# A modulation product moved into two FFN loops, its sums over partitions made by accumulating transfers

### What is the reference?

```python
def first_block(x, ...):                       # x: (1, 256, 1024)
    h = x
    for layer in range(2):
        hn = rms_norm(h, mix_norm[layer])
        h = h + (hybrid_ab_mixer(hn, ...) if layer == 0 else rwkv7_time_mix(hn, ...))
        h = h + swiglu(rms_norm(h, ffn_norm[layer]), ...)   # hidden 2816
    return rms_norm(h, final_norm)

def second_block(x, c, ...):
    c_act = jax.nn.silu(c)                     # (1, 1024)
    mod = c_act @ w_ada[0] + b_ada[0]          # (1, 6144)
    shift1, scale1, gate1, shift2, scale2, gate2 = split(mod, 6)
    h = rms_norm(x, g_pre_mix) * (1.0 + scale1) + shift1
    y = token_mixer(h, ...)                    # glu, conv, attention, gates
    x = x + gate1 * rms_norm(y, g_post_mix)
    h = rms_norm(x, g_pre_mlp) * (1.0 + scale2) + shift2
    y = jnp.square(jax.nn.relu(h @ w_mlp_in)) @ w_mlp_out
    return x + gate2 * rms_norm(y, g_post_mlp)
```

### Which lines change?

Half of the blocks of `w_ada` (shift1, scale1, shift2) are now accumulated in ffn0, six instructions in each of eight of its steps, the other half (scale2 and the gates) in ffn1 in the same manner. A block is 128 x 4 x 512, so the instructions are 96 of 512 columns and no longer 192 of 256. The accumulator of each half is stored to DRAM (1.5 MB), and seven transfers from DRAM to DRAM, each adding one half of the rows to the other, sum over the partitions. The columns are read back by transfers of single elements. The gate rows are scaled as columns, written back and loaded by broadcast. TensorE's sums over partitions go; in the first glu 12 and 8 matmuls of 128x128 on the identity stand where the two bursts of 16 stood. ScalarE and VectorE wait for the first store after ffn0.

```diff
+            def columns_in(md, n, m_, order, name="mod_in"):
+                pool.dma_start(modc[:, m_ * KT:(m_ + 1) * KT], md[0, n * D:(n + 1) * D].rearrange(order, p=P), allow_slow_non_contiguous=True)                    .then_inc(S(name), 16)
+            def partition_sums(md, acc, name):
+                pool.dma_start(md, acc).then_inc(S(name + "_stored"), 16)
+                pool.wait_ge(S(name + "_stored"), B(name + "_stored") + 16)
+                rows = md.rearrange("p (a n) -> p a n", n=D)
+                for i in range(7):
+                    m = P >> (i + 1)
+                    pool.dma_start(rows[0:m], rows[m:2 * m], accum_op=ALU.add, max_dma_last_dim=4 * D).then_inc(S(name + "_tree"), 16)
+                    pool.wait_ge(S(name + "_tree"), B(name + "_tree") + 16 * (i + 1))
+            pool.wait_ge(S("ffn0.gl"), B("ffn0.gl") + 1)
+            pool.wait_ge(S("acc_zero"), B("acc_zero") + 2)
+            load_bias(ADA_PARTS[0:3])
+            for j in range(3):
+                load_ada(j)
+            for j in range(3, NADA_EARLY):
+                load_next_ada(j)
+            pool.wait_ge(S("ada_step"), 4 * NADA_EARLY)
+            partition_sums(ada_md, wide[:, 0:3 * D], "ada")
...
+            pool.wait_ge(S("ada_step"), 4 * NADA)
+            partition_sums(gate_md, wide[:, 0:3 * D], "gate")
+            for n, m_ in enumerate(ADA_PARTS[3:6]):
+                columns_in(gate_md, n, m_, "(p k) -> p k" if n else "(k p) -> p k", "mod_in_2")
+            pool.wait_ge(S("gates"), B("gates") + 2)
...
+            for n, dst in ((1, GB1(W)), (2, side[:, :])):
+                pool.dma_start(dst, gate_md[0, n * D:(n + 1) * D].partition_broadcast(P)).then_inc(S("gate_in"), 16)
...
-                pe.wait_ge(S("ada_step"), B("ada_step") + 8 * NADA)
-                pe.wait_ge(S("ffn1.add"), B("ffn1.add") + 2)
-                modulation_columns((0, 1), 0)
+                spin(7, 12)
                 tile_transposes("pre", 0)
-                modulation_columns((3, 4), 1)
                 s0, s1 = arrive(("glu", 0, 0)), plan.at["glu", 0, 1][0]
+                spin(7, 8)
...
-            linear("glu", "pre.xl", 4, c0=1, free=glu_free, after={(1, 0): turn_u(0), (1, 1): gate_rows, (2, 0): turn_u(1), (3, 0): turn_u(2)})
+            linear("glu", "pre.xl", 4, c0=1, free=glu_free, after={(1, 0): turn_u(0), (2, 0): turn_u(1), (3, 0): turn_u(2)})
...
+            act.wait_ge(S("ada_stored"), B("ada_stored") + 16)
             for t, k in ((0, 1), (1, 0)):
                 act.wait_ge(S("mix1.T"), B("mix1.T") + 2 * t + k + 1)
...
-                v.wait_ge(S("mod_T"), B("mod_T") + n + 1)
-                link(v.tensor_copy(modc[:, m_ * KT:(m_ + 2) * KT], ps[:, n, m_ * KT:(m_ + 2) * KT]))
+                name = ("mod_in", "mod_in_2")[n]
+                v.wait_ge(S(name), B(name) + 48)
...
-            ffn_loop("ffn1", u_, (5, 7, 3, 5), before_gl=lambda: split(("glu", 0, 0)))
+            ffn_loop("ffn1", u_, RIDE1, before_gl=lambda: split(("glu", 0, 0)))
...
+            v.wait_ge(S("gate_stored"), B("gate_stored") + 16)
             v.memset(upad[:, :, 0:CK - 1], 0.0)
...
-                for n, dst in enumerate((gb1, gb2)):
-                    for b in range(2):
-                        o = slice(b * 512, (b + 1) * 512)
-                        v.tensor_tensor(dst[:, o], ps[:, 4 + 2 * n + b, :], W(6, n * D + b * 512, 512), ALU.mult).then_inc(S("gates"), 1)
+                for n, m_ in enumerate((2, 5)):
+                    o = modc[:, m_ * KT:(m_ + 1) * KT]
+                    v.tensor_tensor(o, o, gpost[:, n * KT:(n + 1) * KT], ALU.mult).then_inc(S("gates"), 1)
...
+RIDE0 = [0] * 2 + [6] * 8 + [0]
+RIDE1 = [6] * 8 + [0] * 3
```

More of the change, by code:

```diff
@@ L122 @@
     "dma_5": (("x_first", 16), ("sgu_gain", 16), ("inverse_stored", 32)),
+    "dma_6": (("ada_stored", 16), ("ada_tree", 112), ("mod_in", 48), ("gate_stored", 16), ("gate_tree", 112), ("mod_in_2", 48),
+              ("gate_back", 32), ("gate_in", 32)),
     "pool_1": (("ones", 1), ("fold", 16)),
@@ L127 @@
     "pe_3": (("mix0.T", 4), ("ffn1.T", 4)),
-    "pe_4": (("spatial", 2), ("mod_T", 2)),
+    "pe_4": (("spatial", 2),),
     "pe_5": (("pooled_T", 2), ("pre.T", 4)),
-    "pe_6": (("yb_T", 2), ("gates_T", 1)),
+    "pe_6": (("yb_T", 2),),
     "pe_7": (("ya_T", 2), ("u_T", 4)),
@@ L176 @@
     "act_34": (("wkv.hc", 4), ("post1.sq", 4)),
-    "act_35": (("acc_zero", 3), ("post1.std", 2)),
+    "act_35": (("acc_zero", 4), ("post1.std", 2)),
     "act_36": (("gate_out", 4), ("pre2.sq", 2)),
@@ L194 @@
     "dve_16": (("mix1.hT", 8), ("glu", 8)),
-    "dve_17": (("mix1.hn", 4), ("gates", 4)),
+    "dve_17": (("mix1.hn", 4), ("gates", 2)),
     "dve_18": (("mixed", 8), ("fin.rs", 1), ("lat_rs", 1)),
@@ L403, in build @@
         ccol, unused, first = sm(8), sm(1), sm(1)
-        modc = sm(48)
+        modc, gpost = sm(48), sm(16)
         left, left_eps = sm(4), sm(4)
@@ L677, in build, with ada_raw @@
         ada_src = A["w_ada_2"][0].rearrange("(p k) n -> p k n", k=KT)
-        NADA = 6 * D // 256
-        ada_raw = [W3(w, KT) for w in (7, 9, 3, 4)]
-        ada_acc = wide[:, 0:6 * D]
+        ada_loaded = [S(f"ada{i}") for i in range(3)]
+        def ada_raw(j):
+            return W3((7, 2, 3)[j % 3] if j < NADA_EARLY else (7, 9, 3)[j % 3], 4)
+        ada_md, gate_md = [nc.dram_tensor(n, (P, 3 * D), F32).ap() for n in ("ada_sums", "gate_sums")]
         @block.gpsimd
@@ L698, in load_ada, with load_next_ada, load_bias @@
             def load_ada(j):
-                for b in range(2):
-                    n0 = ADA_AT(2 * j + b)
-                    pool.dma_start(ada_raw[2 * (j % 2) + b], ada_src[:, :, n0:n0 + 256])\
-                        .then_inc(S(f"ada{2 * (j % 2) + b}"), 16)
+                n0, _, k = ADA_PLACE(j)
+                pool.dma_start(ada_raw(j), ada_src[:, 4 * k:4 * k + 4, n0:n0 + 512]).then_inc(ada_loaded[j % 3], 16)
+            def load_next_ada(j):
+                pool.wait_ge(S("ada_step"), 8 * ((j - 3) // 2) + 7 + (j - 3) % 2)
+                load_ada(j)
+            def load_bias(parts):
+                for n, m_ in enumerate(parts):
+                    pool.dma_start(wide[0:1, n * D:(n + 1) * D], A["b_ada_2"][:, m_ * D:(m_ + 1) * D]).then_inc(S("acc_bias"), 16)
+            def columns_in(md, n, m_, order, name="mod_in"):
+                pool.dma_start(modc[:, m_ * KT:(m_ + 1) * KT], md[0, n * D:(n + 1) * D].rearrange(order, p=P), allow_slow_non_contiguous=True)                    .then_inc(S(name), 16)
+            def partition_sums(md, acc, name):
+                n = acc.shape[1]
+                pool.dma_start(md, acc).then_inc(S(name + "_stored"), 16)
[5 more added lines that the diff above has]
+                    pool.wait_ge(S(name + "_tree"), B(name + "_tree") + 16 * (i + 1))
+            pool.wait_ge(S("wst_masked"), B("wst_masked") + 1)
+            pool.wait_ge(S("ffn0.gl"), B("ffn0.gl") + 1)
+            pool.wait_ge(S("acc_zero"), B("acc_zero") + 2)
+            load_bias(ADA_PARTS[0:3])
+            for j in range(3):
+                load_ada(j)
+            for j in range(3, NADA_EARLY):
+                load_next_ada(j)
+            pool.wait_ge(S("ada_step"), 4 * NADA_EARLY)
+            partition_sums(ada_md, wide[:, 0:3 * D], "ada")
+            for n, m_ in enumerate(ADA_PARTS[0:3]):
+                columns_in(ada_md, n, m_, "(k p) -> p k")
             vv = W3(6, NT)
-            pool.wait_ge(S("wst_masked"), B("wst_masked") + 1)
             pool.wait_ge(S("scaled"), B("scaled") + 16)
@@ L756, in _ @@
             pool.wait_ge(S("y_gated"), B("y_gated") + 2)
[L757 to L762, removed]
-                load_ada(j)
+            for j in range(NADA_EARLY, NADA_EARLY + 3):
+                load_ada(j)
+            pool.wait_ge(S("acc_zero"), B("acc_zero") + 4)
+            load_bias(ADA_PARTS[3:6])
+            for j in range(NADA_EARLY + 3, NADA):
+                load_next_ada(j)
+            pool.wait_ge(S("ada_step"), 4 * NADA)
[3 more added lines that the diff above has]
+            pool.wait_ge(S("gates"), B("gates") + 2)
+            for n, m_ in ((1, 2), (2, 5)):
+                pool.dma_start(gate_md[0, n * D:(n + 1) * D].rearrange("(p k) -> p k", p=P), modc[:, m_ * KT:(m_ + 1) * KT]).then_inc(S("gate_back"), 16)
+            pool.wait_ge(S("gate_back"), B("gate_back") + 32)
+            for n, dst in ((1, GB1(W)), (2, side[:, :])):
+                pool.dma_start(dst, gate_md[0, n * D:(n + 1) * D].partition_broadcast(P)).then_inc(S("gate_in"), 16)
         @block.tensor
@@ L1550, in turns @@
                 def turns():
-                    if c:
-                        pe.wait_ge(S("gates"), B("gates") + 4)
                     pe.wait_ge(S("glu"), B("glu") + 2 * (c + 1))
@@ L2040, in _, with zeros @@
             act.wait_ge(S("ffn0.rs"), B("ffn0.rs") + 1)
+            def zeros(i):
```

(81 more changed lines are left out.)

### Where does the old version spend its time?

How to read it: one execution, slowest core, us unless ns; L and a number is a source line. 1 busy time by engine, 2 the same in 40 slices (tenths; PEclk the granted TensorE clock), 3 DMA queues, 4 the chain that set the end, 5 groups by cost and what they waited for, 6 DMA issues and landing times.

```text
span 1101.8 us, 18585 instructions
## 1 busy us (share of the span) xinstructions
PE 1076.2 (98%) x7422; PEld 906.7 (82%) x7422; DVE 814.3 (74%) x1163; ACT 550.6 (50%) x682; POOL 49.7 (5%) x58
## 2 busy tenths in 40 slices
PE   9999999999999998999999999999999999999997
PEld 8888888888778777777788888898967888999996
DVE  5665544538689788788999987999997877555554
ACT  6545543436455545553343556375545665444443
POOL 0000000000000441001111000000000000000000
PEclk9999999999999999999999999999999999999999
DMA  9695556453344321969999954374621553565632
GB/s 317 224 273 190 171 172 227 153 192 115 115 153 139 76 54 54 315 213 326 362 330 357 311 188 153 105 230 132 221 78 39 191 191 115 178 204 163 217 117 112
DMA packets 138413, 205.85 MB, mean 187 GB/s; under 512 B 19608, under 2 KB 95661, under 8 KB 138350
## 3 DMA queue, kind: packets, MB, share of 16 engines
q1 hardware_dynamic: 128996, 177.94, 49.6%
q0 software_dynamic: 6560, 25.19, 6.6%
q10 hardware_dynamic: 2794, 1.84, 0.5%
HBM read 202.33 MB, written 1.57 MB: 185 GB/s over the span
## 4 chain that ended last, share of the span: by engine, by line
PE 79%; DVE 13%; DMA 3%; ACT 3%; issue 2%; SPq 0%; POOL 0%; DVEq 0%; ACTq 0%
PE ps L769 22%; PE ps L771 22%; PE ps L770 22%; DVE wl L2594 3%; PE ps L1243 2%; PE ps L995 2%; DMA raw<-in_ffn_w_up 1%; PE ps L1683 1%; DVE wide L3386 1%; DVE wide L2708 1%; PE ps L846 1%; ACT wh L1806 1%; PE ps L1511 1%; PE ps L1180 1%; PE ps L1665 1%
## 5 line engine op out<-in xcount | busy, mean ns | idle before, releaser
L2594 DVE TENSOR_TENSOR wl<-raw,wh 128x2048 fp32r<-128x2048 f32 (+2 forms) x154 | 345.1, 2246 | 84.8 <-ACT wh L1806 84.5
L769 PE MATMUL ps<-wh,xh 128*128 128x512 f32 (+3 forms) x856 | 335.3, 392 | 4.2 <-DVE wl L2594 1.8
L771 PE MATMUL ps<-wl,xh 128*128 128x512 f32 (+3 forms) x856 | 328.3, 384 | 0.0
L770 PE MATMUL ps<-wh,xl 128*128 128x512 f32 (+3 forms) x856 | 327.8, 383 | 0.0
L1806 ACT ACTIVATE wh<-raw 128x2048 fp32r<-128x2048 f32 (+2 forms) x154 | 286.9, 1878 | 50.0 <-PE ps L771 28.4
L769 PEld LDWEIGHTS ps<-wh,xh 128*128 128x128 f32 x856 | 160.9, 188 | 38.5 <-DVE wl L2594 3.8
L771 PEld LDWEIGHTS ps<-wl,xh 128*128 128x128 f32 x856 | 160.8, 188 | 31.6
L770 PEld LDWEIGHTS ps<-wh,xl 128*128 128x128 f32 x856 | 161.0, 188 | 30.2 <-issue 1.0
L769 PE MATMUL ps<-wh,gh 128*128 128x512 f32 x288 | 112.8, 392 | 1.9 <-issue 1.1
L770 PE MATMUL ps<-wh,gl 128*128 128x512 f32 x288 | 112.3, 390 | 0.0
L771 PE MATMUL ps<-wl,gh 128*128 128x512 f32 x288 | 112.1, 389 | 0.0
(11 more groups left out here) (452 smaller groups left out, 1286.0 us busy)
## 6 DMA issues: line engine op xcount, KB each, us to landing
wide<-in_w_ada POOLq DMA_DIRECT2D x24, 1024.0 KB, 9.9
raw<-in_ffn_w_gate SPq DMA_DIRECT2D x44, 512.0 KB, 4.6
raw<-in_ffn_w_up SPq DMA_DIRECT2D x44, 512.0 KB, 5.6
raw<-in_ffn_w_down SPq DMA_DIRECT2D x22, 1024.0 KB, 5.2
raw<-in_w_mlp_in SPq DMA_DIRECT2D x16, 1024.0 KB, 7.1
raw<-in_w_mlp_out SPq DMA_DIRECT2D x16, 1024.0 KB, 4.9
raw<-in_w_in SPq DMA_DIRECT2D x16, 512.0 KB, 4.9
raw<-in_w_in SPq DMA_DIRECT2D x8, 1024.0 KB, 5.3
```

The lines of the kernel that those rows point to most:

```text
L769: pe.matmul(o, lh, rh, start=start, stop=False)
L770: pe.matmul(o, ll, rh, start=False, stop=False)
L771: return pe.matmul(o, lh, rl, start=False, stop=stop)
L2594: v.tensor_tensor(wl[:, s, 0:width], raw[:, s, 0:width], f32(wh[:, s, 0:width]), ALU.subtract).then_inc(lo_ready[s], 1)
```

### How long did it take before?

| | us |
|---|---|
| median of 3 runs | 1103.56 (1101.98 to 1103.9) |
| span of the profiled execution | 1101.8 |
| TensorE busy | 1076.2 (98%) |
| VectorE busy | 814.3 (74%) |
| ScalarE busy | 550.6 (50%) |
| GpSimd busy | 49.7 (5%) |

### Did it help?

Run time went up by 1.1%.

The changed kernel takes 1115.69 us (median of 5 runs, 1112.57 to 1117.01) against 1103.56 us, a ratio of 1.0114 with a 95% interval of 1.0098 to 1.013: slower by 12 us, where 1098 us were forecast.

A forecast was written before the change was run, and what follows sets the result against it. TensorE was taken to bound the kernel wherever the change acts. Gains of 3.43 us (gate rows), about 1.8 us (second burst) and 2 us (ffn1) made 7.2 us; less about 1.7 us, this gave 1098.0 us, range 1094.0 to 1102.5.

The forecast's parts named there:

- takes the other half for nothing: In ffn0: the added half of the modulation work, some 36 us of VectorE time and 100 GB/s, costs 0 us.
- to gain 2 us from losing half of the work: In ffn1: with half the blocks it falls back from 162.9 us to ffn0's pace of 160.9, 2 us gained.
- The strongest way to a slower kernel: ffn0 loses 2 us to transfers; store, tree and reads delay the mixer some 6 us: 1106 us; slower 0.10.
- 3.43 us (gate rows): Within the glu: the gate rows leave TensorE's queue, 3.43 us gained.
- 1.8 us (second burst of matmuls against ones): At the glu's start: 16 fp32 matmuls, 3.57 us, become 8, 1.8 us, which leaves about 1.8 us gained.
- both bursts: At the glu's start: 3.57 us each become 2.7 and 1.8 us; first saving hidden, second leaves about 1.8 us.
- The 1.7 us taken off for a nearly full VectorE: After the glu starts: a faster TensorE runs into VectorE, nearly full with the convolution taps; about 1.7 us less gain.

### Why was the prediction wrong?

**The main cause.** The changed kernel is slower because VectorE stands still in the midst of eight FFN steps, 55.8 us in all, for a block of `w_ada` whose load (8.7 us) went out only about 1 us earlier. The subtractions that make the low parts of TensorE's weights stand behind these waits in VectorE's program, and TensorE runs dry in five places, 12.4 us in all. Two blocks are used as a pair, in eight instructions. With shares that end where a pair ends (eight instructions in each of six steps of an FFN, in place of six in each of eight), no such wait is left and the kernel takes 1100.5 us in place of 1115.7. With the same shares shifted by two instructions ten waits return, and it takes 1114.2 us. With shares of 4 and 8 in the very steps that carried six each, so that pairs end where shares end, it takes 1098.6 us. The Trainium skill says in "PSUM — Partial Sum Buffer", section "Engine vs sequencer instructions", that the queues of ScalarE, VectorE and GpSimd are strictly first in, first out; this trace agrees: the two weight splits behind the wait began at 153.72, after the load had landed at 151.1.

**The step that failed** was that ffn0, the first FFN, "takes the other half for nothing": it was put at 0 us and cost 14.2 us (175.1 us against 160.9). Of these, 10.0 us go when the shares end with the pairs (165.1 us), and 3.3 us when the clearings of the accumulator are set apart as well (161.8 us), so that 0.9 us stay for all the added work and traffic. The step added busy times and mean rates: some 36 us of VectorE work to 82.45 in 161, and 100 GB/s to 191. Both sums were about right (an instruction of 512 columns takes 0.745 us, and was put at 0.74; in ffn0 VectorE was busy for 113 us, and the transfers moved 255 GB/s over the longer stage), and said nothing about when each block comes. In the kernel before the same wait was almost absent, 0.2 us in all. There four buffers held two whole pairs, and a step's instructions stood in four places of it and not in one; no run tells these two apart, and none tried a fourth buffer. The diff showed three buffers, the condition for each load and six instructions a step against eight a pair; counting them forward for four steps would have shown two steps whose next block can't be there. The same blind spot hit ffn1, the second FFN, which was to gain 2 us from losing half of the work: it grew from 162.9 to 168.3 us.

**The clearings of the accumulator on ScalarE** (two of 1.86 us behind ffn0's first step) did not appear in the sum at all, which puts them at nothing without a reason. Together they leave TensorE idle for 2.4 us at once; set one step apart, with the modulation steps moved back too, the kernel took 1097.3 us in place of 1100.5 with both together. ScalarE was busy for only 73 of 161 us in ffn0 before, again an average that hid a place without room.

**The strongest way to a slower kernel** was sought in the transfers: contention, the store, and the tree behind ffn0. That way wasn't taken. With all of that traffic in place and only the shares changed to eight in six steps, ffn0 took 165.1 us and, with the clearings apart, 161.8 us, against 160.9 before. The stretch between the FFNs, in which the first tree and its reads run, is 1.3 us longer in both than before; whether the tree is the reason was not tested.

**What was right.** The terms that were forecast as gains came, nearly in their sizes. Behind ffn1 the changed kernel is 5.3 us shorter (446.6 us against 451.9; 446.4 to 447.8 in its four variants), where 3.43 us (gate rows) and 1.8 us (second burst of matmuls against ones) were forecast. From ffn1's last subtraction to the glu's first matmul with its weights it is 1.2 us shorter (13.1 us against 14.3), which is what both bursts give: TensorE now waits 0.47 and 0.57 us for VectorE behind them, so part of the second saving is hidden too. The gate rows give 3.4 us; the remaining 0.6 us come further on. The 1.7 us taken off for a nearly full VectorE were not lost. ffn1 together with the stretch ahead of it, 394.8 us before, is 392.7 us without the waits (eight instructions in each of six steps), 2.1 us less, where 2 us were forecast; ffn1 alone is 3.4 us shorter and the stretch 1.3 us longer, so that this match is in part luck. The version without waits and with the clearings apart has a span of 1095.2 us, 6.6 us under the one of before, and a ratio of 0.9943 (0.9925 to 0.9961): the sum of 7.2 less 1.7 us fits that kernel, not the one that was to be predicted, and it fits because ffn0's 0.9 us and the smaller gain of the bursts are made up for by the 1.7 us that were not lost.

**Open.** How the loss is shared between idle time and the lower clock that followed is known for ffn0 alone. Against the kernel with eight instructions in six steps, which has the same clearings and the same clock of 0.89 at their place, ffn0 is 10.0 us longer: 7.2 us more idle time, and 2.8 us more busy time for the same 730 matmuls. With those shares shifted by two instructions the clock stayed at 1.00 behind 110 us, and ffn0 was still 8.3 us longer than with eight in six steps, 6.8 us of it idle time. So the lower clock is the smaller part there; for ffn1 it was not worked out.

### What carries over to other kernels?

Work put into the idle time of an engine that runs in order needs its inputs at that place in the program, not on average: for each piece of it, note which event lets its load go out and how much later in the same queue it is wanted, and hold that against the time the load takes to land. Where buffers are fewer than two whole groups, let each share of riding work end where a group ends, so that the load has the rest of the step to land. A row whose idle column names a transfer, on an engine that isn't the bottleneck, is worth a look whenever that engine also feeds the bottleneck.

### What did the runs show of the hardware?

- The tree of accumulating transfers between DRAM buffers takes its time in steps: 9.3 us from issue to landing for the first (768 KB), 2.3 us for the shortest (median 4.2 us). From the store of the 1.5 MB accumulator to the issue of the last column read, 41.5 us passed for ffn0's half (256.5 to 298.0) and 44.7 us for ffn1's (622.2 to 666.9). All of it ran beside other work.
- The granted clock went below full behind single idle times of TensorE of 2.1 to 3.35 us (up to 594.2 and up to 228.4 us in the changed kernel; 0.89 from 585 to 600 us, 0.91 from 230 to 245), but not always. The 2.72 us up to 156.1 left it at 1.00. With the clearings together it was 0.89 from 94 to 110 us in the kernel with eight instructions in six steps, and 1.00 in the same stretch with shares of 4 and 8, which has the same idle time of 2.5 us. The matmuls behind that idle time, first where it fell and then where it did not, are in the lines below; they start every 0.43 us at the lower level (1.2 GHz) and every 0.23 us at the full one (2.4 GHz). The Trainium skill tells in "TensorE: Matmul & The Clock Gate", section "Part 1: The HAM clock gate (the "warmup" mystery)", of a clock that depends on how busy the engine has been; these rows agree that idle time comes ahead of the dips, and show that like idle times can end either way.
- A `scalar_tensor_tensor` of 512 fp32 columns took 0.745 us, one of 256 columns 0.476 us; the busy time of all of them fell from 79.1 to 65.6 us with half as many.

The matmuls of the second item:

```profile
106.70 0.77 PE L819 MATMUL ps<-wh,xh 128*128 128x512 f32 x1 [2.47 <-DVE wide L2751]
107.26 0.63 PE L820 MATMUL ps<-wh,xl 128*128 128x512 f32 x1
107.69 0.63 PE L821 MATMUL ps<-wl,xh 128*128 128x512 f32 x1
```

```profile
106.60 0.47 PE L819 MATMUL ps<-wh,xh 128*128 128x512 f32 x1 [2.48 <-DVE wide L2751]
106.91 0.39 PE L820 MATMUL ps<-wh,xl 128*128 128x512 f32 x1
107.14 0.39 PE L821 MATMUL ps<-wl,xh 128*128 128x512 f32 x1
```
